# Six of the 31 convolution taps of two tiles move from VectorE to GpSimd

**Profile.** One profiled execution on the slowest core, in us unless ns is written; L12 is line 12 of the kernel. 1 busy time (PEld: TensorE's weight loads), 2 busy tenths in 40 slices (PEclk: granted clock), 3 DMA queues, 4 the chain that ended last, 5 costly groups with the idle time before them and its releaser, 6 DMA issues.

```text
span 1843.2 us, 31014 instructions
## 1 busy us (share of the span) xinstructions
PE 1798.8 (98%) x12370; PEld 1595.6 (87%) x12370; DVE 1360.2 (74%) x2255; ACT 1012.1 (55%) x1687; POOL 83.1 (5%) x161
## 2 busy tenths in 40 slices
PE   7999999999999999999999999999999999999998
PEld 6888888889888888889888888788888888988887
DVE  3758888866765158888888958598989887767664
ACT  3557754766665157664655411555556555456553
POOL 0000000000000000000101100010101010000000
PEclk9999999999999999999999999999999999999999
DMA  5256568433322255558787933588878887536552
GB/s 192 92 183 206 185 214 316 141 110 112 118 91 70 92 189 200 193 199 327 257 290 276 351 127 115 198 305 284 320 253 301 281 315 250 172 115 205 188 189 92
DMA packets 102382, 373.94 MB, mean 203 GB/s; under 512 B 11392, under 2 KB 11552, under 8 KB 101984
## 3 DMA queue, kind: packets, MB, share of 16 engines
q1 hardware_dynamic: 79920, 289.88, 44.8%
q0 software_dynamic: 22320, 82.09, 13.1%
HBM read 370.85 MB, written 1.08 MB: 202 GB/s over the span
## 4 chain that ended last, share of the span: by engine, by line
PE 91%; DVE 4%; ACT 3%; issue 1%; DMA 0%; DVEq 0%; SPq 0%; ACTq 0%
PE ps L509 39%; PE ps L512 21%; PE ps L516 3%; PE ps L1250 3%; PE ps L1973 3%; PE ps L517 3%; PE ps L518 3%; PE ps L887 2%; PE ps L600 2%; PE ps L1999 2%; PE ps L1072 1%; PE ps L1347 1%; PE ps L1358 1%; ACT weights_hi L473 1%; DVE weights_lo L480 1%
## 5 line engine op out<-in xcount | busy, mean ns | idle before, releaser
L480 DVE TENSOR_TENSOR weights_lo<-weight_ring,weights_hi 128x1024 fp32r<-128x1024 f32 x477 | 582.7, 1222 | 154.0 <-ACT weights_hi L473 153.1
L473 ACT ACTIVATE weights_hi<-weight_ring 128x1024 fp32r<-128x1024 f32 x477 | 500.8, 1054 | 195.5 <-PE ps L509 122.3
L509 PE MATMUL ps<-u_halves,weights_hi 128*128 128x512 f32 x2176 | 536.7, 391 | 2.6 <-DVE u_halves L379 1.8
L509 PEld LDWEIGHTS ps<-u_halves,weights_hi 128*128 128x128 f32 x2176 | 400.3, 188 | 83.8 <-DVE u_halves L379 3.4
L512 PE MATMUL ps<-u_halves,weights_lo 128*128 128x256 f32 x2176 | 304.5, 283 | 0.0
L512 PEld LDWEIGHTS ps<-u_halves,weights_lo 128*128 128x128 f32 x2176 | 288.1, 191 | 10.2
L509 PE MATMUL ps<-act_halves,weights_hi 128*128 128x512 f32 x952 | 231.3, 391 | 0.0
L509 PEld LDWEIGHTS ps<-act_halves,weights_hi 128*128 128x128 f32 x952 | 173.5, 188 | 32.4
L710 DVE SCALAR_TENSOR_TENSOR ffn_tiles<-ffn_tiles,cond 128x1024 f32<-128x1024 f32 x144 | 175.2, 1218 | 4.0 <-DMA ffn_tiles<-in_ada 3.8
L622 ACT ACTIVATE ffn_tiles<-ps 128x512 f32<-128x512 f32 x136 | 80.8, 594 | 158.2 <-PE ps L512 158.1
L516 PE MATMUL ps<-u_halves,weights_hi 128*128 128x256 f32 x488 | 145.3, 298 | 8.0 <-DVE u L1744 6.0
(11 more groups left out here) (280 smaller groups left out, 2094.6 us busy)
## 6 DMA issues: line engine op xcount, KB each, us to landing
weight_ring<-in_w SPq DMA_DIRECT2D x545, 512.0 KB, 3.8
ffn_tiles<-in_ada POOLq DMA_DIRECT2D x144, 512.0 KB, 5.7
scaled<-gates_scratch POOLq DMA_DIRECT2D x8, 512.0 KB, 6.1
arena<-in_alibi POOLq DMA_DIRECT2D x1, 1536.0 KB, 6.7
h<-in_x SPq DMA_DIRECT2D x4, 256.0 KB, 4.1
out<-u SPq DMA_DIRECT2D x1, 1024.0 KB, 3.9
consts<-in_consts SPq DMA_DIRECT2D x1, 704.0 KB, 9.4
cond<-in_cond SPq DMA_DIRECT2D x1, 512.0 KB, 10.2
```

The lines of the kernel that those rows point to most:

```text
L473: nc.scalar.activation(w_slot(s)[0], ring[:, n % RING], ACT.Copy).then_inc(hi_ready, 1)
L480: nc.vector.tensor_tensor(lo, ring[:, n % RING], hi.bitcast(F32), ALU.subtract).then_inc(lo_ready, 1)
L509: return nc.tensor.matmul(ps[:, bank], hi, halves, start=start, stop=stop, skip_group_check=True)
```

**Timings so far.**

| what | value |
|---|---|
| median of 3 runs | 1841.67 us (1841.4 to 1844.83) |
| the profiled execution, its own time | 1845.01 us |
| its span | 1843.2 us |
| TensorE matmul busy | 1798.8 us, 98% |
| VectorE busy | 1360.2 us, 74% |
| ScalarE busy | 1012.1 us, 55% |
| GpSimd busy | 83.1 us, 5% |

**Reference program.**

```python
def conv_mixers(h, w_in, conv_a_w, conv_a_b, ln_a_g, ln_a_b, conv_b_w, w_out):
    z = h @ w_in
    a_val, a_gate, b_gate, c_gate, b_val = jnp.split(...)          # five parts of 512
    a = a_val * jax.nn.sigmoid(a_gate)
    a = causal_depthwise_conv(a, conv_a_w) + conv_a_b              # 31 taps
    a = jax.nn.silu(group_layer_norm(a, A_GROUPS, ln_a_g, ln_a_b)) # 8 groups of 64
    bb = b_gate * causal_depthwise_conv(c_gate * b_val, conv_b_w)  # 3 taps
    return jnp.concatenate([a, bb], axis=-1) @ w_out
```

**Modification.** GpSimd gets six taps, 22 to 27, of A tiles 2 and 3. As it starts, behind the fourth `a_prod`, it multiplies tap 22 into `a_sq`, and then for each further tap multiplies into `a_x` and adds that to `a_sq`: 12 products and 10 additions on 128x256, each behind a semaphore of GpSimd's own. VectorE's turns in front of the B tiles become 2, 3, 2 and none. In front of B tile 3 it waits for GpSimd, adds the two sums (one instruction per tile), and does the last three taps. In GpSimd's list the new part stands between the fetches of layers 2 and 3.

```diff
+        POOL_TAPS = range(22, 28)
+
+        def conv_pool(pool):
+
+            pool.wait_ge(a_prod, 4)
+            for j in (2, 3):
+                nc.gpsimd.tensor_scalar(a_sq[:, j], a_pad[:, j, POOL_TAPS[0]:POOL_TAPS[0] + T], col("conv_a_w", 4 * POOL_TAPS[0] + j), None,
+                                        ALU.mult).then_inc(pool_taps, 1)
+            for n, tap in enumerate(POOL_TAPS[1:]):
+                for j in (2, 3):
+                    pool.wait_ge(pool_taps, 2 * n + j - 1)
+                    nc.gpsimd.tensor_scalar(a_x[:, j], a_pad[:, j, tap:tap + T], col("conv_a_w", 4 * tap + j), None, ALU.mult).then_inc(pool_products, 1)
+                for j in (2, 3):
+                    pool.wait_ge(pool_products, 2 * n + j - 1)
+                    nc.gpsimd.tensor_tensor(a_sq[:, j], a_sq[:, j], a_x[:, j], ALU.add).then_inc(pool_taps, 1)
+
...
-                turns = (2, 3, 3, 1)[j]
-                a_taps((2, 3), tap, turns)
-                tap += 3 * turns
+                turns = (2, 3, 2)[j] if j < 3 else 0
+                if turns:
+                    a_taps((2, 3), tap, turns)
+                    tap += 3 * turns
                 if j == 3:
+                    assert tap == POOL_TAPS[0]
+                    dve.wait_ge(pool_taps, 2 * len(POOL_TAPS))
+                    for t in (2, 3):
+                        w(1)
+                        m(nc.vector.tensor_tensor(a_acc[:, t], a_acc[:, t], a_sq[:, t], ALU.add))
                     a_last_taps((2, 3))
...
-            for q in (1, 2, 3):
-                ffn_pool(pool, q)
+            ffn_pool(pool, 1)
+            ffn_pool(pool, 2)
+            conv_pool(pool)
+            ffn_pool(pool, 3)
             ffn_pool(pool, 4)
```

More of the change, by code:

```diff
@@ L1959, in build @@
         a_ln = sem("a_ln")
+        pool_taps, pool_products = sem("pool_taps"), sem("pool_products")
         a_centred, a_sqd, a_var, a_root, a_norm = (sem(n) for n in ("a_centred", "a_squared", "a_var", "a_root", "a_normed"))
```

**Predicted.** TensorE, busy 98% of the span, was taken as the bound, its restart set by VectorE's first `b_done`. Terms 0 + 0 + 6.1 + 0.6 = +6.7 us gave 1848.4 us, range 1841.0 to 1853.0.

**Outcome.** Change in run time: +0.48%.

The changed kernel takes 1849.11 us (median of 8 runs, 1847.22 to 1853.71) against 1841.61 us of the kernel before in the same comparison (8 runs, 1838.27 to 1844.88). The ratio is 1.0048, 95% interval 1.0036 to 1.0060: slower by 7.5 us. The profiled execution took 1848.92 us, with a span of 1847.1 us.

What follows compares the result with a forecast made beforehand.

Steps and rivals of the forecast that it cites:

- The bound: VectorE's 22.9 us from the last `a_product` to the first `b_done` set TensorE's restart; later signals have room.
- The taps taken: Twelve taps off VectorE, two additions added: 4.1 us saved behind the first `b_done`, where TensorE does not wait; 0 us.
- GpSimd's length: GpSimd's 22 instructions have 42 us, 1.9 us each, before VectorE asks for the result; 0 us.
- The unknown: VectorE slowed by GpSimd ahead of the first `b_done`, the two taking turns at reading: 6.1 us, bounds 0 and 11.7.
- the middle between 4.3 and 7.9: VectorE's loss from GpSimd's reading: 7.9 us in full, 4.3 if 3.6 us hide in the taps' unused time.
- The clock: TensorE's lower clock behind a first stall grown to about 8 us: 0 to 1.3 us more, 0.6 taken.
- The first `a_conv`: If VectorE's delay comes early, this signal to TensorE is late by up to 1 us, only dividing the same stall.
- the 7 to 10 us that were to be seen: Sign of being right: TensorE's first restart shows a wait of 7 to 10 us in place of 2.21.
- Side by side: Rival: VectorE and GpSimd do not slow each other, or VectorE goes first; 1841.7 us, within 0.2%; chance 0.36.
- GpSimd late: Rival: GpSimd instructions so long that VectorE, then TensorE, waits for them; 1855.4 us at 3 us each; chance 0.03.
- Faster: Rival: the 4.1 us saved on VectorE count, TensorE waiting for VectorE behind 1132; 1837.6 us; chance 0.04.
- Whole instructions: Rival: VectorE stands still for each whole GpSimd instruction, 11.7 us and 1.3 for the clock; 1854.7 us; chance 0.10.

Runs made afterwards that it cites:

- e3: The changed kernel without GpSimd's part and VectorE's wait and additions for it, six taps of tiles 2 and 3 left out: 1842.10 us, ratio 0.9999.
- e4: The changed kernel with GpSimd's taps starting behind the first `b_done` in place of the fourth `a_prod`: 1842.05 us, ratio 1.0004.
- e6: The kernel before with 1, 3, 2, 3 turns of taps ahead of the B tiles in place of 2, 3, 3, 1: 1837.05 us.
- e1: The changed kernel with GpSimd's 22 products and additions replaced by zero fills, which read nothing in SBUF: 1841.90 us, ratio 1.0004.
- e2: The changed kernel with loop and last taps of tiles 0 and 1 reading PSUM in place of the padded SBUF buffer: 1843.61 us, ratio 1.0011.
- e5: The changed kernel with GpSimd's 12 products alone, its 10 additions left out: 1844.07 us, ratio 1.0018.

**Why the prediction was right, step by step.**

- **The bound.** The 22.9 us of VectorE ahead of the first `b_done` were named as the chain without slack. e3 (taking work behind it is worth nothing), e4 (putting loss behind it costs 0.4 us) and e6 (taking taps from ahead of it pays 3.9 us) all show it.
- **The taps taken, 0.** Right, by e3. VectorE got shorter by its 12 taps, and TensorE's second stall stayed at 2.36.
- **GpSimd's length, 0.** Right in effect, its price too low: 1.03 and 0.87 us, up to twice the 0.53 us of a DMA issue that stood in for them. Done at 1114.97, wanted at 1143.2.
- **The unknown, 6.1 us.** Measured 6.9. The mechanism, turns at reading, fits what e1, e2 and e5 show: a fill does not hold a tap, a tap with one input in SBUF is not held, and an addition holds a tap twice as long as a product. The price of one pass from the trace, 0.25 and 0.49, was near the measured 0.22 and 0.47. The step that failed is the subtraction of 3.6 us that GpSimd was to hide in the pauses of VectorE: the held taps take 0.22 and 0.47 us longer, about the whole pass and not the pass less a pause. 12 x 0.22 + 10 x 0.47 = 7.3, of which 6.9 came, so 0.4 was hidden and not 3.6. The 0.4 us fit the pauses at the ends of the loop's turns: the six last taps, outside the loop, have a pace of 0.397, at which 30 would take 12.0 us and not 12.37, and in the changed kernel no step from one of the 30 to the next is longer than the held taps make it. Taking the middle between 4.3 and 7.9 covered the error: that 6.1 came within 0.8 us of the measured loss is luck of that choice; of its two ends it is 7.9, which hides nothing, that the single taps bear out.
- **The clock, 0.6.** Measured 0.40 (9.26 against 8.86).
- **The first `a_conv`, up to 1 us late.** It made TensorE wait 1.90 us, since the whole loss fell ahead of it: 6.9 us against a slack of 4.9. As said, that only divided the stall; it is why the second bracket alone, 6.99, lies just under the 7 to 10 us that were to be seen.
- **Sum.** +6.7 forecast, +7.5 measured, +7.36 in the trace.
- **The rivals.** Side by side falls by the taps of 696 and 941 ns. GpSimd late falls. Faster falls by e3. *Whole instructions* falls for the taps: one is held 0.47 us by an addition that takes 0.87, and 0.22 by a product that takes 1.03. Its price of 11.7 us came from the DMA issue; with the 20.9 us that GpSimd took, the gap to the 6.9 measured is wider still. It may hold for another kind of instruction: the 1725 ns of one first tap in e2 are its usual 405 and 1.32 us more, longer than one whole GpSimd product of 0.92.

The Trainium skill's rule ("SBUF — State Buffer", section "Who interferes with whom") holds in what collides: two inputs in SBUF against a reader, while an instruction that only writes does not (e1), nor one of VectorE's with a single input in SBUF (e2). That the other side blocks for the whole instruction is not what the taps show: they were held 0.22 and 0.47 us, and the one shown above ended before the product that held it. The prediction's estimate of some 8 us by two pages of the Trainium skill cannot be worked out again from what it states, since it gives no price for a product. The `tensor_scalar` of e2 (one of the first taps) fits another point of that section of the Trainium skill, that such instructions can take both ports; that this is what held it was not shown, and the one in e4 that the last section shows was hardly held.

**What to carry to other kernels.**

Moving work from VectorE to GpSimd is not free of VectorE when both read SBUF: here a tap costs VectorE 0.41 us if it does it, and 0.22 + 0.47 = 0.69 us if GpSimd does it as a product and an addition beside VectorE's two-input instructions, so the offload lost more VectorE time (6.9 us) than it saved (4.1). Before moving work, ask which single signal the bounding engine waits for, and what lies ahead of it: an order that brings that signal sooner (e6, one line) was worth 3.9 us, where the lighter list was worth nothing.

**What was not expected.**

- GpSimd's product by a column takes longer than its addition of two tiles, 0.92 against 0.72 us where VectorE does not disturb it (e2), though it holds VectorE half as long.
- The hold goes both ways: in the changed kernel GpSimd's products and additions have medians 0.12 and 0.15 us above those of e2.
- One of VectorE's first taps was held 1.32 us in e2, far longer than any other tap, with one input in SBUF. In the changed kernel GpSimd had ended before that instruction came, so it cost nothing there. It is not a matter of the operation alone: in e4 the `TENSOR_SCALAR` of B tile 1 falls inside a GpSimd product, and takes 0.40 us where the three others of its line take 0.35. Which property makes the difference was not tried.

```profile
1127.87 0.40 DVE L2145 TENSOR_SCALAR arena<-arena,cols 128x256 f32<-128x256 f32 x1
...
1127.66 0.92 POOL L2066 TENSOR_SCALAR arena<-arena,cols 128x256 f32<-128x256 f32 x1
```

- The clock behind TensorE's first stall is not set by the stall's length alone: e3 has the same 2.23 us, its granted clock reads 1.00 from 1118 to 1128 and its 32 matmuls took 7.17 us, e1 and e4 with 2.23 and 2.22 took 8.86. A stall of 8.89 us in two parts cost hardly more of it than one of 2.21 (9.26 against 8.86).
